# Closing sums of squares of a decoder trunk: all eight tiles summed on TensorE instead of four after two additions on VectorE

### Which function is being tuned?

```
def rms_norm(x, g):
    xf = x.astype(jnp.float32)
    y = xf * lax.rsqrt(jnp.mean(xf * xf, axis=-1, keepdims=True) + NORM_EPS)
    return (y * g.astype(jnp.float32)).astype(x.dtype)
...
        xp = xp + rms_norm(mp, g[1])
        xs = xs + rms_norm(ms, g[1])
        xp = xp + rms_norm(swiglu(rms_norm(xp, g[2]), w_ffn_in[i], w_ffn_out[i]), g[3])
        xs = xs + rms_norm(swiglu(rms_norm(xs, g[2]), w_ffn_in[i], w_ffn_out[i]), g[3])
```

### What was edited?

VectorE's two additions of squares are given up in the seven sub-layers that have them, and with them its waits for `y_squared` there and its count of `post_summed`. TensorE's `half_sums` takes all eight tiles in these sub-layers too, in order, each behind the count of `y_squared` that says that its square is there. The function `half_sums` stays as it is. The additions for the norm before a sub-layer (L1039, L1045) stay too.

```diff
             def post_evac(sub, p, u):
 
-                if p == 3:
-                    dve.wait_ge(y_squared, 5 * sub + 3)
-                    TT(sq[:, 0:2, :], sq[:, 0:2, :], sq[:, 4:6, :], ALU.add).then_inc(post_summed, 1)
                 pair = pair_at[sub, "out"] + p
...
                     nc.vector.tensor_copy(y[:, 2 * p:2 * p + 2, :], src).then_inc(acc_read, 1)
-                if p == 2:
-                    dve.wait_ge(y_squared, 5 * sub + 2)
-                    link(TT(sq[:, 0:2, :], sq[:, 0:2, :], sq[:, 2:4, :], ALU.add))
...
-                half_sums([(sq[:, 0, :], (post_summed, sums_at(sub))), (sq[:, 1, :], None),
-                           (sq[:, 6, :], (y_squared, 5 * sub + 4)), (sq[:, 7, :], (y_squared, 5 * sub + 5))], stat)
+                half_sums([(sq[:, k, :], (y_squared, 5 * sub + (1, 1, 2, 2, 3, 3, 4, 5)[k])) for k in range(KD)],
+                          stat)
```

### What did one profiled run look like?

One profiled execution on the slowest core, in us unless ns is written; L12 is line 12 of the kernel. 1 busy time (PEld: TensorE's weight loads), 2 busy tenths in 40 slices (PEclk: granted clock), 3 DMA queues, 4 the chain that ended last, 5 costly groups with the idle time before them and its releaser, 6 DMA issues.

```text
span 1791.0 us, 33406 instructions
## 1 busy us (share of the span) xinstructions
PE 1741.8 (97%) x14736; PEld 1656.1 (92%) x14736; DVE 901.6 (50%) x1003; ACT 864.9 (48%) x1012; POOL 895.5 (50%) x262
## 2 busy tenths in 40 slices
PE   8999999999979999999999979999999999999998
PEld 7988889999969999999999969999999888899998
DVE  4344445676276673415344355675333444457743
ACT  4555546344455444545455456434454555553343
POOL 3654546655315544575555523555464555564552
PEclk9999999999989999999999989999999999999999
DMA  8778863655433546776656632555668777645552
GB/s 270 247 255 289 297 235 123 201 169 177 154 118 123 186 159 197 206 215 178 191 175 173 195 99 95 182 171 164 213 212 304 254 252 277 205 157 181 169 175 90
DMA packets 306038, 346.19 MB, mean 193 GB/s; under 512 B 7847, under 2 KB 269479, under 8 KB 305887
## 3 DMA queue, kind: packets, MB, share of 16 engines
q1 hardware_dynamic: 264528, 266.59, 47.3%
q10 hardware_dynamic: 41367, 77.48, 12.2%
HBM read 299.47 MB, written 44.82 MB: 192 GB/s over the span
## 4 chain that ended last, share of the span: by engine, by line
PE 89%; DVE 4%; ACT 3%; POOL 2%; DMA 1%; issue 1%; ACTq 0%; DVEq 0%
PE acc L1610 22%; PE acc L1617 22%; PE acc L1611 22%; PE mix L1785 2%; POOL w_lo L1490 2%; PE mix L1874 2%; PE mix L2206 1%; PE mix L1804 1%; PE mix L1774 1%; PE acc L1640 1%; PE acc L1648 1%; PE acc L1644 1%; DMA st<-in_state_ret_dram 1%; PE mix L2048 1%; ACT w_hi L506 1%
## 5 line engine op out<-in xcount | busy, mean ns | idle before, releaser
L1490 POOL TENSOR_TENSOR w_lo<-raw,w_hi 128x2048 fp32r<-128x2048 f32 (+2 forms) x185 | 796.4, 4311 | 581.5 <-ACT w_hi L506 581.5
L1610 PE MATMUL acc<-g_hi,w_hi 128*128 128x264 f32 x2544 | 636.8, 288 | 2.0 <-DVE gate L1258 1.2
L1611 PE MATMUL acc<-g_lo,w_hi 128*128 128x264 f32 x2544 | 627.4, 284 | 0.0
L506 ACT ACTIVATE w_hi<-raw 128x2048 fp32r<-128x2048 f32 (+3 forms) x260 | 456.1, 1756 | 181.0 <-PE acc L1617 72.3
L1610 PEld LDWEIGHTS acc<-g_hi,w_hi 128*128 128x128 f32 x2544 | 478.3, 188 | 9.5 <-issue 7.0
L1611 PEld LDWEIGHTS acc<-g_lo,w_hi 128*128 128x128 f32 x2544 | 480.9, 189 | 1.3
L1018 DVE TENSOR_TENSOR w_lo<-raw,w_hi 128x2048 fp32r<-128x2048 f32 (+1 forms) x75 | 316.3, 4218 | 224.5 <-ACT w_hi L506 224.5
L1617 PE MATMUL acc<-g_hi,w_lo 128*128 128x264 f32 x2544 | 342.3, 285 | 0.0
L1617 PEld LDWEIGHTS acc<-g_hi,w_lo 128*128 128x128 f32 x2544 | 325.2, 188 | 2.5 <-issue 1.3
L1526 POOL TENSOR_TENSOR h_lo<-hid,h_hi 128x528 fp32r<-128x528 f32 x44 | 67.4, 1531 | 222.9 <-ACT h_hi L782 222.9
L1610 PE MATMUL acc<-h_hi,w_hi 128*128 128x264 f32 x664 | 164.0, 284 | 0.0
(11 more groups left out here) (277 smaller groups left out, 2182.6 us busy)
## 6 DMA issues: line engine op xcount, KB each, us to landing
raw<-in_w_ffn_in_dram SPq DMA_DIRECT2D x88, 1024.0 KB, 5.6
raw<-in_w_in_ret_dram SPq DMA_DIRECT2D x48, 1024.0 KB, 7.1
raw<-in_w_in_attn_dram SPq DMA_DIRECT2D x36, 1024.0 KB, 6.4
st<-in_state_ret_dram ACTq DMA_DIRECT2D x64, 512.0 KB, 6.7
out_dram<-st ACTq DMA_DIRECT2D x64, 512.0 KB, 6.6
raw<-in_w_ffn_out_dram SPq DMA_DIRECT2D x32, 768.0 KB, 4.5
raw<-in_w_ffn_out_dram SPq DMA_DIRECT2D x32, 640.0 KB, 4.8
raw<-in_w_out_ret_dram SPq DMA_DIRECT2D x16, 1024.0 KB, 7.2
```

Source lines behind the costliest of these rows:

```text
L506: A(w_hi[:, u % SPL, 0:size[u]], raw[:, u % RAW, 0:size[u]], ACT.Copy).then_inc(hi_split, 1)
L1490: TT(w_lo[:, u % SPL, 0:size[u]], raw[:, u % RAW, 0:size[u]], w_hi[:, u % SPL, 0:size[u]].bitcast(F32), ALU.subtract).then_inc(lo_by_pool, 1)
L1610: MM(out, wh, x_hi[:, ks[k], :], start=first and k == 0, stop=False)
L1611: MM(out, wh, x_lo[:, ks[k], :], start=False, stop=False)
```

### What were the times without the change?

| | |
|---|---|
| time, median of 3 runs | 1791.52 us (1789.81, 1791.52, 1792.73) |
| profiled execution: its time | 1793.17 us |
| profiled execution: span from the first to the last instruction | 1791.0 us |
| TensorE busy | 1741.8 us, 97% of the span |
| VectorE, ScalarE, GpSimd busy | 901.6, 864.9, 895.5 us (50%, 48%, 50%) |
| granted TensorE clock, mean over the span | 0.99 |

### What happened to the run time?

About level: a run takes 0.23% more time than it did.

The changed kernel takes 1796.24 us, median of 12 runs (1792.38 to 1797.63), beside 1791.46 us for the kernel before in 12 runs of the same kind: a ratio of 1.0023, 95% interval 1.0014 to 1.0031, that is 2.5 to 5.6 us slower. The forecast was +4.5 us and 1796.0. The profiled execution took 1796.55 us with a span of 1794.5.

A forecast was written before the change was run, and what follows sets the result against it. TensorE, busy for 97% of the span, was taken to bound the kernel. Added sums of +5.40 us less 0.87 us from GpSimd give +4.53 us on 1791.52, so 1796.0 us, range 1793.4 to 1798.4.

The forecast's parts named there:

- TensorE is late in six tails: Closing norms of all summed sub-layers but sub 4: the sums follow TensorE's last product without a wait, ScalarE's square being ready.
- Rival A: In the tails, ScalarE's last square sets the sum's start, hiding the added tiles; only the gain remains, 1790.6 us; chance 0.08.
- 0.90 us in a tail: Four more tiles, 16 records, prolong TensorE's burst by 0.90 us in each of six tails, 5.40 us together.
- Rival C: In the tails, each eight added records pay their own start, 1.34 us in a tail; 1798.7 us; chance 0.04.
- Sub 4 hides its tiles: In sub 4's tail the added tiles fit TensorE's 1.25 us of idle time, cost nothing and leave 0.35 us.
- VectorE's time is worth nothing by itself: In the tails, the two removed VectorE additions, median 0.70 us each, bring nothing by themselves.
- 0.87 us back from GpSimd: In sub 0 and 6, TensorE's wait for `w_lo` shortens as GpSimd's split ends earlier: 0.44 + 0.43 us gained.
- rival B: In sub 0 and 6, TensorE's whole wait for `w_lo` goes, 3.22 us; 1793.7 us; chance 0.07.
- Without the first addition that split should end 0.44 us earlier: In sub 0, the GpSimd split making the last output unit's `w_lo` ends 0.44 us earlier, and TensorE starts as much earlier.
- 0.70 us for a split: By the skill page's shared-port rule alone, a GpSimd split loses up to the whole addition, 0.70 us; sum 4.0 us.
- A sub-layer without a priced tail should not move by more than a few tenths: Sub-layers outside the six tails: a change above a few tenths of a microsecond would make the prediction fall.

The follow-up runs named there:

- three_tiles: Kernel before with a third VectorE addition (tile 1 into tile 0) in sub 1, 3, 4, 5, 7, TensorE summing three tiles there; ratio 1.0000 to kernel before.
- fourteen_tiles: Changed kernel with tiles 0 to 5 summed twice, so 14 tiles in a tail; ratio 1.0063 to the kernel before.
- vector_part: Kernel before without VectorE's two additions, TensorE summing only tiles 0, 1, 6 and 7; ratio 0.9988 to the kernel before.
- one_addition: Kernel before without the first addition; the second stays and TensorE sums tiles 0, 1, 2, 3, 6 and 7; ratio 1.0001 to the kernel before.
- late_wait: Kernel before with the last output unit's wait for `w_lo` moved behind its first half's products with `w_hi`; ratio 0.9995 to the kernel before.
- late_eight: Edits of late_wait and three_tiles, plus the change itself in sub 0 and 6 alone; ratio 0.9981 to the kernel before, 1789.19 us beside 1792.24.
- tensor_part: Kernel before with VectorE's additions kept and TensorE summing all eight tiles all the same; ratio 1.0031 to the kernel before.
- `both`: Kernel before with the edits of late_wait and three_tiles joined; ratio 0.9988 to the kernel before.
- not_retention: The change made in sub 1, 3, 4, 5 and 7 only, sub 0 and 6 left as in the kernel before; ratio 1.0024 to it.

### Why was the prediction right?

The terms of the sum held in the traces, one by one. That the median lies 0.2 us from the 1796.0 forecast is luck: the interval of the difference is 3 us wide, and the 12 runs of either kernel spread over more than 5.

- *TensorE is late in six tails.* Right: 32 records without a gap in all six, and only with a tile fewer than before does ScalarE's square become the later one (three_tiles). Rival A is out.
- *0.90 us in a tail.* Right: 2.02 - 1.12 = 0.90, and each of the six tails is longer by 0.89 to 0.90 us up to `std`. Rival C is out; the price of 56 ns for one more record holds from 16 to 56 records. The Trainium skill, page "TensorE: Matmul & The Clock Gate", section "Back-to-back issue gap", gives some 81 ns for 128 columns in a steady stream; these rows show less, 56 ns for 132 columns.
- *Sub 4 hides its tiles.* Right to the number, 0.35 us of idle time left; fourteen_tiles shows where it ends.
- *VectorE's time is worth nothing by itself.* Right: vector_part leaves sub 1, 5 and 7 as they were.
- *0.87 us back from GpSimd.* The size was right, 0.49 + 0.46 = 0.95; rival B is out, since 1.14 and 1.13 us of the wait remain. One clause was wrong: "Without the first addition that split should end 0.44 us earlier". Without the first alone it doesn't (one_addition); both have to go. As the change gives up both, the sum didn't suffer. The Trainium skill, page "SBUF — State Buffer", section "Who interferes with whom", says that a VectorE instruction with two SBUF inputs contends with a GpSimd instruction that reads SBUF. The traces agree, and late_wait and late_eight show it from the other side; the 0.70 us for a split that the prediction estimated by that rule is over the 0.43 to 0.5 of the rows.
- *A sub-layer without a priced tail should not move by more than a few tenths.* Sub 2 didn't, but sub 4 did, by 1.32 us, so by this sign the prediction would have fallen. The sign was too strict for one pair of executions: sub 4 differed by more, 3.10 us, between the kernel before and vector_part, which has the same rows in that tail (0.67 us of sums, 1.25 idle, 0.73). It went with the granted clock, and runs of one and the same kernel differ with it too (last section). I take the 1.32 us to belong to the execution, not to the change; that is argued, not shown.

### What carries over to other kernels?

A sum that is moved from an idle engine to the one that sets the end costs its full length wherever it stands between that engine's last product and what waits for it; read the price as the difference of two burst lengths of the same instruction, and ask of each place whether there is idle time ahead of the last input. The same edit can be right in one stage and wrong in another: here it costs 0.90 us in a feed-forward tail, nothing in the attention tail, and in a retention tail about half, since it buys GpSimd's time back there. A wait that is taken away is worth only what the next one leaves; look for the next instruction of two SBUF inputs that will now meet a running split.

### What did the runs show of the hardware?

Back-to-back GpSimd splits and a VectorE addition take turns at the ends of instructions: the addition, 0.70 us by itself, lasted 1.43 to 4.97 us beside them, and the split behind it 5.04 to 5.11 instead of some 4.6, in the kernels before, tensor_part and one_addition. An addition to `xT`, 0.43 us by itself, lasted 1.05 us beside a split in the kernel before (tail of sub 4) and 1.58 to 1.64 in late_wait and `both`. The loss of the split was 0.43 to 0.5 us, less than the addition's own length. An addition that waits while two splits follow each other goes in between them, whichever addition it is.

Part of the spread between executions goes with TensorE's clock at the end of sub 4, with vector_part out of the order. Over the stretch 1040 to 1100 us the granted clock was 0.86 in the execution before, 0.89 after and in not_retention, 0.91 in three_tiles, `both`, late_wait and late_eight, 0.94 in tensor_part, 0.97 in vector_part and 1.00 in one_addition; sub 4 took 364.5, 363.1 and 363.2, 361.9 to 362.2, 360.5, 361.4 and 359.1 us. Between the ends lie 5.3 us, more than the change is worth. Within one kernel it is the same: of the 71 runs of the kernel before that stand beside the experiments, the 31 with a mean clock of 0.990 or 0.991 over the span took 1793.2 us in the mean, the 38 with 0.993 to 0.995 took 1790.6. Of the 12 runs of the changed kernel, the two with 0.995 took 1792.4 and 1792.7 us, the one with 0.991 took 1797.6. Why the clock falls in one run and not in another isn't shown.
